# A two-block transformer layer on one core: retention scores and stick-breaking value products from high and low parts in three single passes

## The edit

The retention's rotated queries and keys are copied to high parts by ACT (`rot_hi`) and DVE subtracts to get low parts; each score product is then three single passes. In stick-breaking, ACT takes the exponential twice, once into a rounded high part and once into full precision, DVE subtracts in place for the low part (`weights_lo`), the values are split into `VH` (ACT) and `VLS` (DVE), and each weights-by-values product is three single passes. The high part of the second head's weights lies where the softplus tile `SP` was, so the next round's softplus waits for the value products. In the last round all value tiles go through both engines, where before ACT and DVE took two each. The scratch space for dynamic DMA is set to 1024.

```diff
--- before.py
+++ after.py
@@ -201,6 +201,7 @@
         VH = under("vh", [128, 4, T], F32R)
         QK0 = alloc(root, "qk0", [128, 4, T])
         ACC = alloc(root, "acc", [128, 4, T])
+        KQL = under("kql", [128, 4, T], F32R)
         KM = alloc(root, "km", [128, 8, 256])
         KQ = KM[:].rearrange("p (a b) m -> p a (b m)", b=2)
         VM = QK0[:].rearrange("p a t -> p (a t)").rearrange("p (b c) -> p b c", b=2)
@@ -246,14 +247,21 @@
             SCL = under("scl", [128, 1280], F32R)
             SC = alloc(ph, "sc", [128, 1280])
             VL = alloc(ph, "vl", [128, NB, T], F32R)
+            KQH = alloc(ph, "kqh", [128, 4, T], F32R)
             BN = alloc(ph, "bn", [128, NB, 10])
             SQB = TM + [alloc(ph, "sqb", [128, T])]
         with ExitStack() as ph:
             MH = alloc(ph, "mh", [128, 4, T], F32R)
             ML = alloc(ph, "ml", [128, 4, T], F32R)
-            ZZS = [alloc(ph, f"zz{i}", [128, 1280]) for i in range(2)]
+            VLS = alloc(ph, "vls", [128, NB, T], F32R)
+            ZZS, ZLS = [], []
+            for i in range(2):
+                ZLS.append(under(f"zl{i}", [128, 1280], F32R))
+                ZZS.append(alloc(ph, f"zz{i}", [128, 1280]))
+
             SPL = under("spl", [128, 1280], F32R)
             SP = alloc(ph, "sp", [128, 1280])
+            ZHS = [alloc(ph, "zh", [128, 1280], F32R), SPL]
             ONR = alloc(ph, "onr", [128, 128], F32R)
             BIG = alloc(ph, "big", [128, 128])
             LWR = under("lwr", [128, 128], F32R)
@@ -268,9 +276,10 @@
         SOFF = [0, 512, 896, 1152]
         LONG = slice(0, SOFF[3])
         QR, KR = KQ[:, 0:2, :], KQ[:, 2:4, :]
+        QRH, KRH, QRL, KRL = KQH[:, 0:2, :], KQH[:, 2:4, :], KQL[:, 0:2, :], KQL[:, 2:4, :]
         KS, QS = KQ[:, 0:2, :], KQ[:, 2:4, :]
         GR = ACC
-        VS, GS = QK0, ACC
+        GS = ACC
         TRI, BLK = CM[:, 0, :], CM[:, 1, :]
         csh = {n: CH[:, i, :] for i, n in enumerate(CSH)}
         ab = SMV[:, 0:32].rearrange("p (b c) -> p b c", c=8)
@@ -1076,9 +1085,11 @@
                     n = (4 - s) * 128
                     B = 4 + s % 2
                     b = bank(B)
-                    pe.wait_ge(*rtv[("rot", h, 1, 1)])
+                    pe.wait_ge(*rtv[("ql", h, 1)])
                     for d_ in range(2):
-                        t = one(b[:, 0:n], KR[:, d_, s * 128:s * 128 + 128], QR[:, d_, s * 128:T], d_ == 0, d_ == 1)
+                        c = slice(s * 128, s * 128 + 128)
+                        t = three(b[:, 0:n], KRH[:, d_, c], KRL[:, d_, c], QRH[:, d_, s * 128:T], QRL[:, d_, s * 128:T],
+                                  d_ == 0, d_ == 1)
                     t.then_inc(*rtm(("s", h, s)))
                     rel[B] = [(rtv, ("sc", h, s))]
                     yield
@@ -1174,7 +1185,7 @@
                         yield
 
             def values(p, h):
-                ZZ = ZZS[h]
+                ZH, ZL = ZHS[h], ZLS[h]
                 for et in range(2):
                     while flow["hold"] or (p, 2 * h + et) not in flow["g"] or p not in flow["v"]:
                         yield
@@ -1182,10 +1193,11 @@
                     b = bank(B)
                     for s in range(NB):
                         n = (4 - s) * 128
-                        pe.wait_ge(*sta[("w", p, h, s)])
-                        pe.wait_ge(*(sta if p == 3 and s % 2 else stv)[("v", p, s)])
-                        t = one(b[:, T - n:T], VS[:, s, h * 256 + et * 128:h * 256 + et * 128 + 128],
-                                ZZ[:, SOFF[s]:SOFF[s] + n], s == 0, s == 3)
+                        pe.wait_ge(*stv[("wl", p, h, s // 2)])
+                        pe.wait_ge(*stv[("v", p, s)])
+                        c = slice(h * 256 + et * 128, h * 256 + et * 128 + 128)
+                        w = slice(SOFF[s], SOFF[s] + n)
+                        t = three(b[:, T - n:T], VH[:, s, c], VLS[:, s, c], ZH[:, w], ZL[:, w], s == 0, s == 3)
                     t.then_inc(*stm(("o", p, h, et)))
                     rel[B] = [(stv, ("o", p, h, et))]
                     yield
@@ -1228,7 +1240,7 @@
                     if part == "v":
                         tokens(j, X, "b4", SVB[p])
                         for tb in range(NB):
-                            rel[SVB[p][tb]] = [(sta, ("v", p, tb)) if p == 3 and tb % 2 else (stv, ("v", p, tb))]
+                            rel[SVB[p][tb]] = [(stv, ("v", p, tb))]
                         flow["v"].add(p)
                     else:
                         for kk in range(4):
@@ -1717,6 +1729,11 @@
                     if et % 2:
                         yield
 
+            def rot_hi(h, q):
+
+                ac.wait_ge(*rtv[("rot", h, q, 1)])
+                e.activation((QRH, KRH)[q], (QR, KR)[q], ACT.Copy).then_inc(*rta(("qh", h, q)))
+
             FIRST_ROUT = at[("rout", 0)]
             gated = [False] * 4
             for h in range(4):
@@ -1731,6 +1748,8 @@
                 for g in range(3):
                     beat(2)
                     ahead(j + 4 + g + 5)
+                    if g < 2:
+                        rot_hi(h, g)
                 for tb in range(NB):
                     ac.wait_ge(*used[j + 7 if tb == 3 else (j + 7, tb)])
                     if h:
@@ -1791,8 +1810,10 @@
                 e.preload_act_table_set("natural_log_exp_and_others")
                 ac.wait_ge(*stv[("z", p, h, 3)])
                 ac.wait_ge(*sta[("z", p, h, 2)])
-                if h or p:
-                    ac.wait_ge(*stm[("c", p if h else p - 1, 0 if h else 1, 3)])
+                if h:
+                    ac.wait_ge(*stm[("c", p, 0, 3)])
+                elif p:
+                    ac.wait_ge(*stm[("o", p - 1, 1, 1)])
                 F = SP[:]
                 e.activation(F, ZZ[:], ACT.Abs).then_inc(*sta(("abs", p, h)))
                 ac.wait_ge(*sta[("abs", p, h)])
@@ -1808,6 +1829,7 @@
                 for s in range(NB):
                     n, o = (4 - s) * 128, SOFF[s]
                     ac.wait_ge(*stv[("c", p, h, s)])
+                    e.activation(ZHS[h][:, o:o + n], ZZ[:, o:o + n], ACT.Exp)
                     e.activation(ZZ[:, o:o + n], ZZ[:, o:o + n], ACT.Exp).then_inc(*sta(("w", p, h, s)))
                     if s % 2:
                         yield
@@ -1867,20 +1889,23 @@
                     j += 4
                 for part in ("gv" if p == 3 else "vg"):
                     for i in range(4):
-                        beat(2)
-                        ahead(j + i + (4 if p == 3 and part == "v" and i == 3 else 5))
+                        if part == "g" or i < 3:
+                            beat(2)
+                            ahead(j + i + 5)
                         if part == "g":
                             ac.wait_ge(*stv[("g", p, i)])
                             e.activation(GS[:, i, :], GS[:, i, :], ACT.Silu).then_inc(*sta(("g", p, i)))
                             flow["g"].add((p, i))
                     if part == "v":
-                        if p == 3:
-                            for tb in (1, 3):
-                                ac.wait_ge(*used[j + 3 if tb == 3 else (j + 3, tb)])
+                        for tb in range(NB):
+                            ac.wait_ge(*used[j + 3 if tb == 3 else (j + 3, tb)])
+                            if p:
                                 ac.wait_ge(*stm[("o", p - 1, 1, 1)])
-                                e.activation(VS[:, tb, :], PS[SVB[p][tb]][:], ACT.Copy,
-                                             scale=RC[:, tb:tb + 1]).then_inc(*sta(("v", p, tb)))
-                            ahead(j + 8)
+                            e.activation(VH[:, tb, :], PS[SVB[p][tb]][:], ACT.Copy,
+                                         scale=RC[:, tb:tb + 1]).then_inc(*sta(("v", p, tb)))
+                            if tb % 2:
+                                beat()
+                        ahead(j + (8 if p == 3 else 9))
                         flow["v"].add(p)
                     j += 4
             while len(bg.todo) > 1:
@@ -2571,6 +2596,11 @@
                 for g in range(3):
                     beat(2)
                     low(j + 4 + g + 4)
+                    if g:
+                        q = g - 1
+                        ve.wait_ge(*rta[("qh", h, q)])
+                        e.tensor_tensor((QRL, KRL)[q], (QR, KR)[q], (QRH, KRH)[q].bitcast(F32), ALU.subtract).then_inc(
+                            *rtv(("ql", h, q)))
                 for tb in range(NB):
                     ve.wait_ge(*rta[("v", h, tb)])
                     if h:
@@ -2636,7 +2666,17 @@
                     e.tensor_tensor(ZZ[:, o:o + n], ZZ[:, o:o + n], PS[4 + s % 2][:, 0:n], ALU.subtract).then_inc(
                         *stv(("c", p, h, s)))
                     if s % 2:
+                        if s == 3:
+                            weights_lo(p, h, 0)
                         yield
+                weights_lo(p, h, 1)
+
+            def weights_lo(p, h, i):
+
```

(18 more changed lines are left out.)

## What the kernel has to compute

```python
def retention_chunkwise(q, k, v):            # 4 heads, q and k 256 wide, v 512 wide
    scores = jnp.einsum('bhid,bhjd->bhij', qc, kc) * intra_decay
    o = jnp.einsum('bhij,bhje->bhie', scores, vc)
    ...

def stick_breaking_attention(q, k, v):       # 8 heads, q and k 128 wide, v 256 wide
    z = jnp.einsum('bhqd,bhkd->bhqk', qb, k) * scale
    causal = key_idx[None, :] < t_idx[:, None]
    log_not = jnp.where(causal, jax.nn.log_sigmoid(-z), 0.0)
    suffix = lax.cumsum(log_not, axis=3, reverse=True) - log_not
    weights = jnp.where(causal, jnp.exp(jax.nn.log_sigmoid(z) + suffix), 0.0)
    return jnp.einsum('bhqk,bhke->bhqe', weights, v)
```

## The kernel as it stood

| | |
|---|---|
| median of 3 executions | 1794.11 us |
| lowest, highest | 1788.93, 1794.27 us |
| profiled execution, its own time | 1793.55 us |
| its span | 1791.6 us |
| TensorE matmul (PE) busy | 1743.1 us, 97% |
| weight load (PEld) busy | 1441.8 us, 80% |
| VectorE (DVE) busy | 1044.6 us, 58% |
| ScalarE (ACT) busy | 689.9 us, 39% |
| mean granted TensorE clock | 0.987 |
| chain that ended last | PE 85%, DVE 11%, issue 2%, ACT 1% |

### Its profile

The page is one execution under the profiler, slowest core; times in us unless marked ns, Lnnn a source line. Parts: engine busy times, 40 slices in busy tenths (PEclk is TensorE's granted clock), DMA queues, the critical chain, the costliest instruction groups (busy, mean ns, idle before and its releaser), DMA issues.

```text
span 1791.6 us, 23508 instructions
## 1 busy us (share of the span) xinstructions
PE 1743.1 (97%) x9629; PEld 1441.8 (80%) x9629; DVE 1044.6 (58%) x1544; ACT 689.9 (39%) x1035; POOL 197.4 (11%) x165
## 2 busy tenths in 40 slices
PE   9999988899999999999999999999999999999997
PEld 6777776789789888888898887878798878787786
DVE  5677787447428954955876553445556444354445
ACT  4543334345335322322352322232255544253352
POOL 0343643112012000000010000000010000000001
PEclk9799999999999999999999999999999999999999
DMA  5111112242122232332322222222222222222221
GB/s 194 48 49 48 36 60 71 82 153 76 43 71 83 95 111 78 113 99 73 123 94 98 73 95 80 97 82 82 73 84 72 71 78 76 82 83 71 83 71 48
DMA packets 45145, 147.70 MB, mean 82 GB/s; under 512 B 4976, under 2 KB 8944, under 8 KB 45040
## 3 DMA queue, kind: packets, MB, share of 16 engines
q1 hardware_dynamic: 45040, 146.21, 25.1%
HBM read 144.09 MB, written 2.10 MB: 82 GB/s over the span
## 4 chain that ended last, share of the span: by engine, by line
PE 85%; DVE 11%; issue 2%; ACT 1%; POOL 0%; DMA 0%; SPq 0%; DVEq 0%; ACTq 0%; POOLq 0%
PE ps L463 25%; PE ps L458 20%; PE ps L459 20%; PE ps L460 20%; DVE sl L1909 2%; DVE acc L2105 2%; DVE y L2281 1%; DVE ca L1964 1%; DVE xl L2298 1%; DVE h L2291 0%; ACT sh L1264 0%; PE ps L1104 0%; DMA raw<-in_wqkv 0%; DVE ss L2071 0%; DVE pad L1955 0%
## 5 line engine op out<-in xcount | busy, mean ns | idle before, releaser
L1264 ACT ACTIVATE sh<-raw 128x1024 fp32r<-128x1024 f32 x260 | 271.3, 1054 | 446.0 <-PE ps L460 320.9
L1909 DVE TENSOR_TENSOR sl<-raw,sh 128x1024 fp32r<-128x1024 f32 x260 | 326.8, 1265 | 138.3 <-ACT sh L1264 138.2
L458 PE MATMUL ps<-xh,sh 128*128 128x512 f32 (+1 forms) x664 | 267.3, 403 | 0.0
L460 PE MATMUL ps<-xl,sh 128*128 128x512 f32 (+1 forms) x664 | 257.1, 387 | 0.0
L459 PE MATMUL ps<-xh,sl 128*128 128x512 f32 (+1 forms) x664 | 257.0, 387 | 0.0
L458 PE MATMUL ps<-sh,xh 128*128 128x512 f32 x384 | 156.0, 406 | 0.0
L460 PE MATMUL ps<-sl,xh 128*128 128x512 f32 x384 | 150.2, 391 | 0.0
L459 PE MATMUL ps<-sh,xl 128*128 128x512 f32 x384 | 149.9, 390 | 0.0
L458 PEld LDWEIGHTS ps<-xh,sh 128*128 128x128 f32 x664 | 126.5, 190 | 26.6 <-issue 2.4
L460 PEld LDWEIGHTS ps<-xl,sh 128*128 128x128 f32 x664 | 126.7, 191 | 25.4
L459 PEld LDWEIGHTS ps<-xh,sl 128*128 128x128 f32 x664 | 126.7, 191 | 24.0 <-issue 1.7
(11 more groups left out here) (384 smaller groups left out, 3316.5 us busy)
## 6 DMA issues: line engine op xcount, KB each, us to landing
raw<-in_wup SPq DMA_DIRECT2D x44, 512.0 KB, 3.5
raw<-in_wdn SPq DMA_DIRECT2D x24, 512.0 KB, 3.4
raw<-in_rqk SPq DMA_DIRECT2D x16, 512.0 KB, 4.0
raw<-in_rv SPq DMA_DIRECT2D x16, 512.0 KB, 3.5
raw<-in_rg SPq DMA_DIRECT2D x16, 512.0 KB, 4.6
raw<-in_rout SPq DMA_DIRECT2D x16, 512.0 KB, 3.4
raw<-in_sv SPq DMA_DIRECT2D x16, 512.0 KB, 3.4
raw<-in_sg SPq DMA_DIRECT2D x16, 512.0 KB, 3.4
```

The source lines that it names most:

```text
L458: e.matmul(dst, wh, ah, start=start, stop=False, skip_group_check=True)
L460: return e.matmul(dst, wh, al, start=False, stop=stop, skip_group_check=True)
L1264: e.activation(SH[j % NSPL][:], RAW[j % NRAW][:], ACT.Copy).then_inc(*hi(j))
L1909: e.tensor_tensor(SL[j % NSPL][:], RAW[j % NRAW][:], SH[j % NSPL][:].bitcast(F32), ALU.subtract).then_inc(*lo(j))
```

## Timing with the edit

Run time stayed within half a per cent, down by 0.34%.

| | before | after |
|---|---|---|
| median of 12 executions | 1794.19 us | 1787.07 us |
| lowest, highest | 1788.93, 1796.29 us | 1779.68, 1790.66 us |
| profiled execution: span, granted clock | 1791.6 us, 0.987 | 1778.2 us, 0.993 |

The ratio is 0.9966, 95% interval 0.9954 to 0.9979: faster by 0.34%, 6 us (4 to 8). The executions of either kernel differ by more than that among themselves, and the two profiled ones by 13.4 us, so the traces are best compared stretch by stretch.

The account below looks back on a forecast made before the run. TensorE was taken to set the pace in both changed stages. Savings of 6.4 us (values), 2.5 (scores) and 1.4 (change of kind) made 10.3 us, less 0.8 for late value splits: 1785 us predicted, range 1780 to 1797.

Parts of the forecast that it names:

- the forecast of a small gain: Whole kernel: 1785 us predicted; faster by over 0.3% given 0.59, within 0.31, slower 0.10.
- 10.3 us from TensorE: Both changed stages: 6.4 us from 16 value products, 2.5 from 8 score products, 1.4 from the change of kind.
- TensorE bounds both stages, and the extra work of DVE and ACT hides: Both changed stages: TensorE always busy; new DVE and ACT work, some 1 to 1.5 us each, fills idle time.
- A single pass of 128 columns costs 0.06 us: Narrow piece of each changed product: 0.06 us by trend, so three passes of each width take 1.76 us, saving 0.40.
- 0.09 us lost at the change of kind in each of 16 score blocks: Retention scores: 16 separate blocks each lose 0.09 us behind full-precision products; single passes save that, 1.4 us.
- 0.8 us for the late split of the last values: Last stage, after the last projection: last value tile passes ACT then DVE before the final products, charged 0.8 us.
- The rival, a narrow pass of 0.21 us and no gain at all: Changed products: 128-column single pass costs as much as full precision, product 2.2 us, time 1795; chance four in ten.

Follow-up runs that it names:

- the second: Changed kernel as it is, run again beside the kernel before on one chip: 1786.11 us against 1791.79, ratio 0.9968 (0.9955 to 0.9981).

## Afterwards

### Why the forecast of a small gain held, and what in its sum was wrong

The changed kernel is faster because a product of 1280 moving columns holds TensorE for 1.93 us in three single passes and held it for 2.16 us in full precision, and TensorE sets the pace of both stages that have the 24 such products. Between four points that all traces share (the first rotation of the retention's queries, the first and the last stick-breaking score, the end) this gives 5.4 us: 2.1 from the 8 score products, 3.3 from the 16 value products. By the medians it was 7.1 us in the first comparison (1794.19 to 1787.07, ratio 0.9966, 0.9954 to 0.9979) and 5.7 in the second. With only the score products changed, the stretch that holds them was 2.1 us shorter than before, and those behind it 0.1.

The forecast was 1785 us with 1780 to 1797 as its range, made of 10.3 us from TensorE less 0.8 us for a late wait. The direction and the mechanism held; the sum of 9.5 us was nearly twice the 5.4. That 1787.07 lies so near to 1785 is in part luck: the first comparison of medians gave more than the shared points do.

- **TensorE bounds both stages, and the extra work of DVE and ACT hides: right.** The new copies, exponentials and subtractions raised DVE from 54.58 to 62.54 us and ACT from 67.47 to 73.28 in a stretch of 124, and TensorE stayed busy in all of it. With only the scores changed their stretch had the same 421.4 us as with everything changed.
- **A single pass of 128 columns costs 0.06 us: wrong, the main miss.** It was carried on from 0.23 us at 512 columns and 0.12 at 256. It costs 0.11. With every piece of the changed products cut to 128 columns the kernel took 1821.43 us, 33.8 us more than the changed kernel between the shared points: 1.41 for a product that then has 30 passes in place of 12, just 0.11 us a pass. Cut to 64 columns a pass cost 0.11 us as well at full clock. So it is a floor for one pass and no rate per column, and the loads of 128 columns of weights, one for each pass, start 0.11 us apart with it; loads of 8, 64 and 128 columns have records of 88, 136 and 188 ns, 0.83 ns a column. The trace before, though it has no single pass of 128 columns, showed this floor: 32 passes of one column, each with a load of 128, took 3.49 us. Three narrow passes cost 0.34 us where the forecast had 0.18, in each of 24 products: 3.8 us of its sum. The Trainium skill ("TensorE: Matmul & The Clock Gate", section "Back-to-back issue gap") says that load and matmul together set the spacing and names about 81 ns for 128 columns; the rule holds here, but these operands measured 0.11 us, and that decides.
- **0.09 us lost at the change of kind in each of 16 score blocks: wrong.** The 0.09 us, by which the pass behind a full-precision product starts its successor late, belong to the cost of the product itself, which goes by its columns: two full-precision products of 512 columns cost 1.72 us in one block before, just 0.4 of two products of 2.16. So 16 x 0.09 = 1.4 us should have been 8 x 0.09 = 0.7. The four score blocks of a head cost 4.33 us before and 3.82 after: 0.51 a head and 2.0 in four, and 2.1 were measured.
- **0.8 us for the late split of the last values: too much.** In the first product after the last projection the narrow pass waits for the last value tile's low part, which DVE ends at 1734.16 us. That product costs 2.17 us and not 1.93, so the wait is 0.24 us, once; the wide passes of the first three tiles cover the rest.
- **The rival, a narrow pass of 0.21 us and no gain at all: out.** It would have made the kernel cut to 128 columns about 105 us slower than the changed one, not 34. But it pointed at the right piece. With only the narrow piece of the value products put back in full precision, 0.22 us in place of 0.34, the kernel took 1782.03 us where the whole change took 1786.11 and the kernel before 1791.79 on the same chip, and was 2.1 us shorter than the whole change between the shared points. On pieces of 128 columns the change costs time, and the wider ones pay for it.

Corrected, the sum is 2.0 us from the scores and 16 x (2.16 - 1.93) - 0.24 = 3.4 from the values, 5.4 in all, which is what the stretches show. Within the values it is rougher: the twelve products of the middle stretch should give 2.8 us and gave 2.5, and where those 0.3 went stays open.

The rest of the difference of 13.4 us between the two profiled executions is not the change's: 8.0 us lie ahead of all changed work, and by 120 us they had arisen; TensorE was granted 0.80 and 0.97 of its clock from 50 to 100 us. The same changed kernel had 0.80 and a start longer by 5.9 us in another execution, and the kernel before, with nothing but the DMA scratch size changed, had 0.86 and no time clear of its usual one (ratio 0.9994, 0.9979 to 1.0009). Among executions with a mean clock of 0.993, three of the kernel before took 1785.37 to 1785.94 us and three of the changed one 1779.98 to 1780.05.

### What to carry to other kernels

Cost a matmul by the distance between starts, and give each pass a floor: here 0.11 us at full clock, the load of 128 columns of weights, so that a pass gets hardly cheaper below 256 moving columns. To find such a floor in a trace, look for its narrowest passes, whatever they compute. Three single passes beat full precision at 512, 384 and 256 columns and lose at 128, so choose by piece and not by product; the kernel does so in its running sums, where `LONG` leaves the piece of 128 columns in full precision. Where executions differ by more than the change is worth, measure the stretches between instructions that both traces have: here they repeated within 0.1 us while whole executions ranged over 11.

### What the runs showed of the hardware that was not expected

The granted clock can fall while TensorE is busy with narrow passes. With every piece cut to 64 columns TensorE's records show it busy all the time, but its clock fell from 2.4 to 1.2 GHz in the midst of a product, a pass went from 0.11 to 0.21 us, and the mean clock of the span was 0.947. In the run with pieces of 128 columns it was 1.00 from 1387 to 1730 us, which holds the stick-breaking rounds. So the kernel cut to 64 took 201 us more than the changed kernel between the shared points, where the floor alone had been put at 113.

The kernel before has the same in a place that the change does not touch. Behind the 32 passes of one column from 329.11 us the wide passes start 0.43 us apart and not 0.23:

```profile
333.04 0.63 PE L459 MATMUL ps<-sh,x2lu 128*128 128x512 f32 x1
333.47 0.63 PE L460 MATMUL ps<-sl,x2hu 128*128 128x512 f32 x1
```

Its windows view has the clock (third number from the end), with TensorE busy throughout in both windows:

```profile
329.00:332.50 3.50, 3.50 (x34) 3.46 (x32) 0.77 (x1) 0.58 (x2) 0.00 (x0) 1.00 0.42 135
332.60:336.00 3.40, 3.40 (x9) 2.36 (x9) 0.85 (x2) 0.52 (x1) 0.00 (x0) 0.52 0.02 10
```

The Trainium skill ("TensorE: Matmul & The Clock Gate", section "What's actually happening") has the clock at one of two levels and nothing between; the two windows inside the product cut to 64 columns agree, 1.00 and 0.50.
